# Joint activation tables for the norms behind the second FFN, and a new order of the block sums ahead of the heads

## What was changed

In the pairs of the second FFN's down stage ScalarE now also asks for the table set that holds both Ln and Exp; before, only the first FFN's did. Ahead of the heads, the halves of block sum 4 are made ahead of those of block sum 1; those of sum 1 move into the first head turn, on ScalarE behind the copies of product 0, on VectorE behind the first operand. The high halves of the weights of product 4 move behind those copies too.

```diff
+T_ORDER = {0: (2, 3, 1, 4), 1: (2, 3, 4, 1), 2: (2, 3, 1, 4)}
...
                     if k in (2, 3, 4, 6):
-                        pe.wait_ge(t_ready, 8 * p + {2: 0, 3: 2, 4: 4, 6: 6}[k] + e + 1)
+                        n = {2: 2, 3: 3, 4: 1, 6: 4}[k]
+                        pe.wait_ge(t_ready, 8 * p + T_ORDER[p].index(n) * 2 + e + 1)
...
                     if p == DOWN_PAIRS and q == 0:
 
                         act.dma_start(mask_raw, masks).then_inc(masks_loaded, 16)
+                    if p == DOWN_PAIRS:
                         ln_exp_tables()
...
                 if isinstance(h, int) and h == 1:
                     t_high(1, 4, (7, 8))
-                    first_highs("heads")(4)
                 if with_norm:
                     onorm(h - 2, RMS)
                 chain_copies("heads", p0, 0)
+                if isinstance(h, int) and h == 1:
+                    first_highs("heads")(4)
+                    t_high(1, 1, (1, 3))
                 exps_32(hh)
...
             f_sigmoid(3)
-            t_high(1, 1, (1, 3))
             ln_exp_tables()
             head_turn(1, False)
...
-                at = (2, 3, 1, 4).index(n) * 2 + e
+                at = T_ORDER[p].index(n) * 2 + e
...
                     t_lows(1, 4)
 
-                    dve.wait_ge(t_ready, 16)
+                    dve.wait_ge(t_ready, 14)
...
                 operand(W[3], K_, hh, 1)
+                if isinstance(h, int) and h == 1:
+                    t_lows(1, 1)
                 minus_ref(W[1], 32, 15)
...
             decay_keys(0)
-            t_lows(1, 1)
             t_block(1, (4,))
             head_turn(1, False)
```

## The program it belongs to

```python
def rmsnorm(x, g):
    xf = x.astype(jnp.float32)
    y = xf * lax.rsqrt(jnp.mean(xf * xf, axis=-1, keepdims=True) + EPS)
    return (y * g.astype(jnp.float32)).astype(x.dtype)

...
    x = x + 0.5 * rmsnorm(swiglu(rmsnorm(x, gains[0]), w_ffn1_gu, w_ffn1_down), gains[1])
    h = rmsnorm(x, gains[2])
    z = h @ w_in
    q, fz, iv, og, u, ga, gb = jnp.split(z, IN_SPLITS, axis=-1)
...
    o, s_new = hgrn_chunked(qh, k, vh, logf, s_hgrn.astype(jnp.float32), chunk)
...
    x = x + rmsnorm(m @ w_out, gains[3])
    x = x + 0.5 * rmsnorm(swiglu(rmsnorm(x, gains[4]), w_ffn2_gu, w_ffn2_down), gains[5])
    e = p.astype(x.dtype) @ w_ple_proj
    gate = jax.nn.sigmoid(rmsnorm(x, gains[6]) @ w_ple_gate)
    x = x + rmsnorm(gate * e, gains[7])
```

## The kernel as it stood

| what | value |
|---|---|
| median of 3 runs | 2361.01 us (2355.22 to 2371.65) |
| profiled execution, its own time | 2364.31 us |
| its span | 2362.3 us |
| PE, PEld busy | 2289.4 us (97%), 1965.7 us (83%) |
| DVE, ACT, POOL busy | 1560.5, 1277.6, 1331.3 us |
| PE waits in 2150 to 2270 us | 4.1 us for ACT L2057, 3.5 for DVE L2228, 1.6 for ACT L1587 |
| PE waits in 720 to 780 us | 6.0 us for DVE L2716, 2.6 for ACT L1764 |

### One profiled run, no edit

The page is one execution under the profiler, slowest core; times in us unless marked ns, Lnnn a source line. Parts: engine busy times, 40 slices in busy tenths (PEclk is TensorE's granted clock), DMA queues, the critical chain, the costliest instruction groups (busy, mean ns, idle before and its releaser), DMA issues.

```text
span 2362.3 us, 54549 instructions
## 1 busy us (share of the span) xinstructions
PE 2289.4 (97%) x20460; PEld 1965.7 (83%) x20460; DVE 1560.5 (66%) x2612; ACT 1277.6 (54%) x2304; POOL 1331.3 (56%) x1019
## 2 busy tenths in 40 slices
PE   8999999999998999999999999999999999999898
PEld 7788888888887888888878888887888888888786
DVE  7877777635589777777982332389777677344755
ACT  6454544433675666666563433664545554335875
POOL 3677877677515555555644443306778777676120
PEclk9999999999999999999999999999999999999999
DMA  3122222443520111111111122321232323435102
GB/s 131 58 90 90 85 76 85 150 142 109 170 87 21 48 43 43 40 40 43 49 55 40 53 62 80 112 95 37 76 104 81 94 83 128 147 126 180 50 19 74
DMA packets 155236, 194.93 MB, mean 83 GB/s; under 512 B 13168, under 2 KB 102512, under 8 KB 155120
## 3 DMA queue, kind: packets, MB, share of 16 engines
q1 hardware_dynamic: 111920, 153.59, 20.7%
q10 hardware_dynamic: 43200, 39.83, 5.1%
HBM read 155.49 MB, written 37.88 MB: 82 GB/s over the span
## 4 chain that ended last, share of the span: by engine, by line
PE 64%; POOL 10%; DVE 9%; issue 6%; ACT 5%; DMA 3%; SPq 1%; ACTq 0%; POOLq 0%; DVEq 0%
PE bank L1065 16%; PE bank L1068 15%; PE bank L1067 15%; POOL ring L926 5%; PE bank L1032 5%; PE bank L1033 4%; PE bank L1034 4%; DMA ring<-weights 3%; POOL ring L930 3%; DVE hid L2193 1%; ACT ring L1383 1%; POOL wtmp L930 1%; PE bank L1198 1%; DVE ops L2357 1%; DVE hid L2347 1%
## 5 line engine op out<-in xcount | busy, mean ns | idle before, releaser
L1065 PE MATMUL bank<-ops,ring 128*128 128x264 f16 x4112 | 1138.3, 277 | 18.1 <-DVE work L2394 6.5
L1068 PE MATMUL bank<-ops,ring 128*128 128x264 f16 x4112 | 1137.5, 277 | 0.0
L1067 PE MATMUL bank<-ops,ring 128*128 128x264 f16 x4112 | 1137.5, 277 | 0.0
L926 POOL TENSOR_TENSOR ring<-ring 128x512 f16<-128x512 f32 (+1 forms) x492 | 657.2, 1355 | 292.5 <-ACT ring L1398 292.5
L1398 ACT ACTIVATE ring<-ring 128x512 f16<-128x512 f32 (+1 forms) x492 | 286.8, 614 | 504.8 <-POOL ring L930 488.9
L1065 PEld LDWEIGHTS bank<-ops,ring 128*128 128x128 f16 x4112 | 404.0, 98 | 89.8 <-issue 13.2
L1068 PEld LDWEIGHTS bank<-ops,ring 128*128 128x128 f16 x4112 | 403.2, 98 | 61.3
L1067 PEld LDWEIGHTS bank<-ops,ring 128*128 128x128 f16 x4112 | 403.4, 98 | 59.8
L911 POOL TENSOR_TENSOR ring<-wtmp,ring 128x512 f16<-128x512 f32 x107 | 130.6, 1225 | 345.7 <-ACT ring L1339 345.1
L1032 PE MATMUL bank<-hid,ring 128*128 128x264 f16 x1068 | 295.7, 277 | 2.5 <-issue 1.3
L1033 PE MATMUL bank<-hid,ring 128*128 128x264 f16 x1068 | 295.5, 277 | 0.0
(11 more groups left out here) (229 smaller groups left out, 3644.0 us busy)
## 6 DMA issues: line engine op xcount, KB each, us to landing
ring<-weights SPq DMA_DIRECT2D x363, 256.0 KB, 2.7
ops<-spill SPq DMA_DIRECT2D x16, 1056.0 KB, 7.6
ring<-weights SPq DMA_DIRECT2D x120, 128.0 KB, 2.5
spill<-hid ACTq DMA_DIRECT2D x42, 264.0 KB, 3.0
spill<-hid ACTq DMA_DIRECT2D x20, 528.0 KB, 5.0
ops<-spill SPq DMA_DIRECT2D x8, 792.0 KB, 5.6
hid<-xT SPq DMA_DIRECT2D x8, 528.0 KB, 8.5
hid<-out_x ACTq DMA_DIRECT2D x8, 528.0 KB, 7.6
```

The source lines that it names most:

```text
L926: nc.gpsimd.tensor_tensor(low(slot, kh), weight_source(name, k, kh), high(slot, kh), ALU.subtract)\
L1065: nc.tensor.matmul(out, whi, xhi, start=(kk == 0 and fresh(name, k)), stop=False, skip_group_check=True)
L1067: nc.tensor.matmul(out, whi, xlo, start=False, stop=False, skip_group_check=True)
L1068: mm = nc.tensor.matmul(out, wlo, xhi, start=False, stop=end, skip_group_check=True)
```

## A guess before measuring

The prediction took TensorE (97% busy) to bound the kernel, so only its idle time or clock in two seams counts. 9.5 us behind the second FFN plus 2 ahead of the heads, 11.5 off 2361, gave 2349.5 us, range 2342 to 2358.

## On the chip

New time over old: 0.997, so close to no change.

The changed kernel took 2354.26 us (median of 17 runs, 2345.70 to 2360.48) against 2361.01 us before (17 runs, 2353.24 to 2371.65). The ratio is 0.997 with a 95% interval of 0.9958 to 0.9982, that is 7.1 us less, between 4.2 and 9.9 us. A single execution scatters by more than the change is worth, so the two traces are compared by stretches and not by their spans.

The account below looks back on a forecast made before the run.

Parts of the forecast that it names:

- The loads lie in the chain and TensorE pays for them: Behind the second FFN: 12 table loads, 15.4 us of ScalarE, lie in the norm chain; TensorE idles 2.74 and 4.09 us.
- The price of the loads, 9.5 us: Seam behind the second FFN: about 2.5 and 3 us of idle, 3.5 of clock cost, 0.5 of smaller waits go.
- one with small idle: First FFN's seam: its norms already run without loads, with small idle and a clock of 1.00 throughout.
- the whole cost of the low clock at 4.2 us: Behind the second FFN's two stalls: clock of 0.66 and 0.50 costs 0.34 x 5 + 0.50 x 5; 3.5 us of it goes.
- Each pair of loads lies in the chain: Norms behind the second FFN: each pair lies in the chain norm, VectorE update, squares, next norm matmul.
- the prediction's way to slower: Low halves stall TensorE ahead of the heads and norms behind the second FFN turn out VectorE-bound: 2367 us together.
- The heads keep 2 us: Ahead of the heads: two low halves of 2.41 us leave VectorE's chain ahead of the scan; TensorE keeps about 2 us.
- the idle for the first operand stays long, and the clock's dip with it: Ahead of the heads: TensorE's idle for the first operand (0.12 us busy in 740 to 745) stays long, the dip stays.
- The sum, 11.5 us: Whole kernel: 9.5 us behind the second FFN plus 2 us ahead of the heads, off 2361 us.
- The rival that forecast a stall at the fifth product for the moved low halves: Ahead of the heads: moved low halves delay the fifth product's operand, TensorE stalls with another clock dip; part of the 2367 us case.

## Looking back

### Why the prediction was right in its direction and too large

**The loads lie in the chain and TensorE pays for them: right, and the main cause.** The seam behind the second FFN, the stage that norms its output for the next stage group by group, reloaded ScalarE's tables 12 times at 1.28 us, as a load stood ahead of each Ln and of each Exp. With the joint load alone the kernel took 2360.86 us against 2366.28 (ratio 0.9966, 0.9949 to 0.9984), and with the loads put into the first FFN's seam as well it took 2372.00 (1.0029, 1.0013 to 1.0044). Over six traces the seam is 94.40, 93.51 and 93.71 us long with the loads and 85.66, 85.62 and 85.62 without: 8.2 us. The Trainium skill (ScalarE: Activation LUTs, Table sets: the hidden batching unit) says that one set holds both functions and that Ln and then Exp need one load; the traces agree only where that set was asked for, as the kernel before loaded twice for each such norm.

**The price of the loads, 9.5 us: too high by 1.3 us.** The prediction let 6.0 us of TensorE's idle time go (2.5 of the 2.74 us in the seam's first long stall, 3 of the 4.09 us in its last, 0.5 us of small waits) and 3.5 us that the low clock cost. In the first traces of the two kernels 5.3 us of idle time and 3.4 us of busy time went. The first stall fell to 1.09 us, only 1.65 gone, because TensorE still waits there for a sum of squares on VectorE; the last fell to 1.39 + 0.22 = 1.61 us, 2.5 gone; and the smaller waits lost 1.2 us, more than forecast. This split is not firm. With the new order of the block sums alone TensorE was idle for 93.51 - 85.28 = 8.23 us of the seam, and in a repeat of the whole change for 85.62 - 79.97 = 5.65 us, so only 2.6 us of idle time and 5.3 us of busy time lie between these two: in the repeat TensorE waits 1.80 us for a sum of squares early in the seam, which it does not in the first trace of the change. Only the length of the seam is the same each time. The first FFN's seam, which the prediction called one with small idle, kept 3.8 to 5.6 us of such waits in the five traces without loads there, and the seam behind the second FFN now keeps 3.9 to 5.7 us.

The prediction put the whole cost of the low clock at 4.2 us, which was summed wrongly and came out right by luck. Its 0.50 x 5 us for the second dip counts 1.60 us of idle time twice: TensorE was busy for 3.40 us of that window (0.50 x 3.40 = 1.7 us). The next window (2250 to 2255), at 0.83, was left out (0.17 x 5 = 0.85 us). By the windows the dips cost 0.34 x 5 + 1.7 + 0.85 = 4.25 us, and no window of the seam is below 1.00 without the loads. So of the 8.2 us about 4.2 are the clock's and the other 4 are waiting, an estimate from these windows: the idle time, put at 6.0 us, is the term that was too large.

**Each pair of loads lies in the chain: not in the middle step.** 15.4 us of loads were removed and 8.2 us came back as time, for the four loads of the middle step were nearly hidden. From one group's "pre" product on VectorE to the next it took 2225.78 - 2207.40 = 18.38 us before and 2220.36 - 2203.14 = 17.22 us after, 1.2 us for four loads of 5.1 us. VectorE itself is the limit there: it was busy for 16.70 us of the step before and for 16.63 us after, and it waited for a norm with loads for only 1.09 us, which is what the step gained. So a part of the prediction's way to slower, norms bound by VectorE, came true in this step. The next step went from 2259.18 - 2225.78 = 33.40 us to 2249.46 - 2220.36 = 29.10 us, 4.3 us for two loads, where the clock had fallen to 0.50 behind the stall. The first step, with six loads, gave the other 3.3 us.

**The heads keep 2 us: not safely.** In front of the heads two low halves left VectorE's chain, and the prediction let TensorE keep the time. With the new order of the block sums alone the first head's turn shortened from 62.0 to 60.4 us, 1.6 us, which is near the forecast; the kernel's time then was 2365.65 us against 2366.28, ratio 0.9992 (0.9975 to 1.001). In a repeat of the whole change the turn was 62.06 us and the lead was lost within it, after a weight sum of GpSimd that took 3.69 us in place of 1.27. That VectorE "had short waits of its own afterwards, so TensorE should keep about 2 us" looked at VectorE and TensorE alone; in that run TensorE then waited 0.6 us for weights that GpSimd sums, which it had not, and 2.1 us in place of 0.7 for copies of ScalarE. That the late sum is the cause is argued from one trace and stays open. That the idle for the first operand stays long, and the clock's dip with it, was right: the idle is 8.0 us, and the clock is 0.50 from 738 to 743, where it was 0.51 from 745 to 750 before.

**The sum, 11.5 us: too high.** The stretches give 8.2 us and 0 to 1.7 us, so 8.2 to 9.9 (the 7.2 us that the same loads cost in the first seam is of that size too). The time fell by 7.1 us (4.2 to 9.9) in 17 runs and by 8.3 us (3.3 to 13.2) in 12 more, and the stretches' sum fits both; 11.5 us lies outside the first interval. The stretch from the "pre" product of the last group to the end is 95.3 to 95.4 us in all traces, so nothing of the seam's gain is given back behind it. The time of 2354.26 us lies in the predicted range of 2342 to 2358, but that range is wide against the change: a gain of 3 us would have been in it too. The rival that forecast a stall at the fifth product for the moved low halves is refuted: no wait of TensorE for the moved low halves shows in any trace.

### What to carry to other kernels

Look in the timeline of ScalarE for table loads between an Ln and an Exp, and ask by hand for the set that holds both, in an earlier stage where ScalarE has time to spare. Price each load by its place: in the chain between two matmuls a pair cost 4.3 us of the seam, with the clock's fall behind the stall, and in the middle of the same seam, where VectorE was busy for 16.7 of 18.4 us, four cost 1.2 us. When work is moved between two engines, ask what a third one makes for the same consumer before the saved time is counted as kept.

### What the runs showed of the hardware

The same stall does not always bring the clock down. In the stretch from 1150 to 1200, where the change does nothing, TensorE's clock was 1.00 in the kernel before and 0.97 in the changed one, and TensorE's longest wait in 1140 to 1250 was 3.0 us in both. In the six traces this wait is always 3.0 us; the clock of the stretch was 1.00 in two and 0.97 in four, and the two traces of the changed kernel differ in it.

Either of GpSimd and VectorE can be the one that is held up at the same place of the same kernel: GpSimd's sum took 1.27 or 3.69 us, VectorE's two products 4.47 or 2.48 us, with starts that lay 0.22 us apart in the one case and 0.07 us in the other. In five of six traces it was VectorE.

The stretch up to the first square of the first seam, which the change does not touch, was between 623.0 and 631.5 us long in the six traces. In the three longest TensorE waits between 100 and 640 us for GpSimd's weights (2.4 to 3.6 us) and for the spilled operands' DMA (1.4 to 2.3 us), which it hardly does in the three others. This scatter of 8.5 us alone is as large as the gain.
